# Weight chunks stored in HBM as four blocks of 128 rows of 2 KB in place of 128 rows of 8 KB

## What was changed

On the host a chunk is written as [4][128][512] floats, so that piece `a` of all partitions lies together (four blocks of 256 KB, rows of 2 KB). Before it was [128][4][512], the four pieces of a partition one behind the other (rows of 8 KB). `w_ada` is treated in the same way. The DMA's source is viewed with the partition first, so every byte lands at the same place in SBUF. Nothing else changes: the same DMAs in the same order, with the same waits.

```diff
-                ada_at[s, k] = stream("ada_used", a["w_ada"][s, k])
+                ada_at[s, k] = stream("ada_used", a["w_ada"][s, k].rearrange("a p n -> p a n"))
...
-            own_at[i] = [stream("pe_used", a[name][n, j]) for j in range(parts)]
+            own_at[i] = [stream("pe_used", a[name][n, j].rearrange("a p n -> p a n")) for j in range(parts)]
...
-                all_at[u].append(stream("pe_used", a[name][n, j]))
+                all_at[u].append(stream("pe_used", a[name][n, j].rearrange("a p n -> p a n")))
...
-                own_at[u].append(stream("pe_used", a[own_names[u][0]][own_names[u][1], j]))
+                own_at[u].append(stream("pe_used", a[own_names[u][0]][own_names[u][1], j].rearrange("a p n -> p a n")))
...
-    slabs = lambda w: whole(w.reshape(w.shape[0] // W, 4, P, w.shape[1] // W, W).transpose(3, 0, 2, 1, 4))
+    slabs = lambda w: whole(w.reshape(w.shape[0] // W, 4, P, w.shape[1] // W, W).transpose(3, 0, 1, 2, 4))
...
-        "w_ada": whole(x["w_ada"][0].reshape(KT, P, 6, 4, W)[:, :, by_use].transpose(2, 0, 1, 3, 4)),
+        "w_ada": whole(x["w_ada"][0].reshape(KT, P, 6, 4, W)[:, :, by_use].transpose(2, 0, 3, 1, 4)),
```

## The program it belongs to

```python
ada = silu(c) @ w_ada + b_ada                      # 2048 x 12288, six vectors
h = rmsnorm(x, g1) * (1 + scale1) + shift1
parts = h @ w_in                                   # 2048 x 12288: q k v | hq ff fb i hg | gate_a gate_b
A = diff_attention(q, k, v)                        # 8 heads, all 256 tokens
B = hgrn2(hq, ff, fb, i, hg)                       # 8 heads, forward and backward scan
y = sigmoid(gate_a) * (A @ w_bra) + sigmoid(gate_b) * (B @ w_brb)
x = x + gate1 * (y @ w_out)
h2 = rmsnorm(x, g2) * (1 + scale2) + shift2
qp = h2 @ w_query                                  # then top-16 of 16384 experts per head
x = x + gate2 * sum_k(gelu(h2 . u[e_k]) * gate_k * v[e_k])   # rows of 2048 from tables u and v
out = rmsnorm(x, g3)
```

## Baseline

| what | before |
|---|---|
| device time, median of 3 runs | 974.22 us (974.0 to 975.41) |
| span of the profiled execution, slowest core | 976.9 us |
| spans of the eight cores in it | 967.8 to 976.9 us |
| bytes moved per core | 323.78 MB |
| of them on the queue of the weight chunks | 253.51 MB in 35136 packets |
| mean rate over the span | 331 GB/s |
| PE / VectorE / ScalarE / GpSimd busy | 64% / 38% / 10% / 8% |

### One profiled run, no edit

How to read it: one execution, slowest core, us unless ns; L and a number is a source line. 1 busy time by engine, 2 the same in 40 slices (tenths; PEclk the granted TensorE clock), 3 DMA queues, 4 the chain that set the end, 5 groups by cost and what they waited for, 6 DMA issues and landing times.

```text
span 976.9 us, 6140 instructions; the slowest of 8 cores (967.8 to 976.9 us)
## 1 busy us (share of the span) xinstructions
PE 626.3 (64%) x2476; PEld 258.4 (26%) x2476; DVE 369.7 (38%) x396; ACT 99.4 (10%) x175; POOL 77.3 (8%) x71
## 2 busy tenths in 40 slices
PE   0240296779997899788977979977667613333235
PEld 0130242324532343234332335332124200000000
DVE  4569764344344333334433112000021194333341
ACT  0110020001101002000102223110021100000000
POOL 0000000000000000000000000000000367332300
PEclk9965589987877769888989978576557755555555
DMA  8999999999999999999999999889999899999995
GB/s 286 330 342 342 341 342 339 337 339 342 342 337 341 344 338 338 338 340 342 341 338 338 341 339 337 311 281 344 346 340 335 285 320 343 341 331 337 341 344 221
DMA packets 45676, 323.78 MB, mean 331 GB/s; under 512 B 5840, under 2 KB 5968, under 8 KB 6480
## 3 DMA queue, kind: packets, MB, share of 16 engines
q1 hardware_dynamic: 35136, 253.51, 76.5%
q0 software_dynamic: 9216, 67.11, 20.1%
q10 hardware_dynamic: 1296, 2.77, 0.8%
HBM read 323.11 MB, written 0.26 MB: 331 GB/s over the span
## 4 chain that ended last, share of the span: by engine, by line
DMA 63%; PE 26%; DVE 7%; POOL 2%; issue 1%; SPq 0%; ACT 0%; DVEq 0%; POOLq 0%
PE ps L602 14%; DMA ring<-v_dram,eidx 8%; DMA ring<-w_v_dram 8%; DMA ring<-u_dram,eidx 7%; DMA ring<-w_query_dram 6%; DMA ring<-w_ada_dram 6%; DMA ring<-w_maj_dram 6%; DMA ring<-w_i_dram 6%; DMA ring<-w_gb_dram 5%; PE ps L616 4%; DVE acc L924 4%; DMA ring<-w_min_dram 3%; DMA ring<-w_out_dram 3%; DMA ring<-w_k_dram 3%; DMA ring<-w_brb_dram 3%; PE ps L640 3%
## 5 line engine op out<-in xcount | busy, mean ns | idle before, releaser
L602 PE MATMUL ps<-ring,hT 128*128 128x512 f32 x576 | 305.0, 689 | 60.9 <-DMA ring<-w_k_dram 16.9
L924 DVE SCALAR_TENSOR_TENSOR acc<-ring,cs,acc 128x2048 f32<-128x2048 f32 x90 | 213.1, 2368 | 223.3 <-DMA ring<-w_ada_dram 221.2
L602 PEld LDWEIGHTS ps<-ring,hT 128*128 128x128 f32 x576 | 122.9, 219 | 230.5 <-issue 155.4
L894 PE MATMUL ps<-ring,fa 128*32 128x512 f32 x224 | 52.3, 1037 | 111.1 <-DMA ring<-v_dram,eidx 75.6
L616 PE MATMUL ps<-ring,hT 128*32 128x512 f32 x448 | 64.7, 664 | 9.5 <-DMA ring<-w_gb_dram 9.4
L1249 DVE CUSTOM_DVE_ANT_0 ring<-ring,h2rep 128x2048 f32<-128x2048 f32 x21 | 47.9, 2291 | 53.1 <-DMA ring<-u_dram,eidx 53.1
L640 PE MATMUL ps<-ones,acc 128*128 128x1 f32 x160 | 26.8, 302 | 57.4 <-DVE acc L924 57.4
L894 PEld LDWEIGHTS ps<-ring,fa 128*32 128x32 f32 x224 | 6.5, 143 | 156.9 <-issue 90.6
L632 PEld LDWEIGHTS ps<-consts,ps_sb 128*128 128x128 f32 x224 | 38.4, 259 | 28.4 <-issue 28.3
L632 PE MATMUL ps<-consts,ps_sb 128*128 128x32 f32 x224 | 41.6, 339 | 1.9 <-ACT qpT L556 0.9
L640 PEld LDWEIGHTS ps<-ones,acc 128*128 128x128 f32 x160 | 26.4, 262 | 60.7 <-DVE acc L924 57.9
(11 more groups left out here) (232 smaller groups left out, 316.9 us busy)
## 6 DMA issues: line engine op xcount, KB each, us to landing
ring<-w_ada_dram SPq DMA_DIRECT2D x96, 1024.0 KB, 27.1
ring<-w_ga_dram SPq DMA_DIRECT2D x16, 1024.0 KB, 24.3
ring<-w_gb_dram SPq DMA_DIRECT2D x16, 1024.0 KB, 27.3
ring<-w_out_dram SPq DMA_DIRECT2D x16, 1024.0 KB, 29.2
ring<-w_query_dram SPq DMA_DIRECT2D x16, 1024.0 KB, 28.9
ring<-w_k_dram SPq DMA_DIRECT2D x8, 1024.0 KB, 25.3
ring<-w_q_dram SPq DMA_DIRECT2D x8, 1024.0 KB, 22.2
ring<-w_v_dram SPq DMA_DIRECT2D x8, 1024.0 KB, 27.4
```

Of the source, the lines that this page charges most:

```text
L602: mm = pe.matmul(ps[t][:, :], hT[:, 4 * j + k, P * t:P * t + P], ring[:, c % RING, k, :], start=(j == 0 and k == 0), stop=(j == 3 and k == 3))
L894: mm = pe.matmul(ps[2][OWN * g:OWN * g + OWN, :], fa[:, (pair // GROUP) % 2, pair % GROUP, :], slots[n % N_SLOTS][:, W * g:W * g + W], sta ...
L924: ins = dve.scalar_tensor_tensor(d, w, cs[:, k:k + 1], d, ALU.mult, ALU.add)
```

## Forecast, written ahead of the run

The prediction took the kernel, where the change acts, to be bound by its DMA transfers at 340 to 342 GB/s. It summed 974.2 + 0, with perhaps 1 us for filling an empty ring more slowly, to 975 us, range 966 to 998 us.

## On the chip

New time over old: 1.055, so slower.

| what | before | after |
|---|---|---|
| device time, median | 974.11 us (4 runs, 973.96 to 975.41) | 1027.66 us (4 runs, 1026.78 to 1028.47) |
| ratio | | 1.055, 95% interval 1.0533 to 1.0566 |
| spans of the eight cores, profiled execution | 967.8 to 976.9 us | 1020.1 to 1026.7 us |
| packets of the weight queue | 35136 | 127296 |

The change made the kernel 5.5% slower. The work of the engines stayed the same: PE was busy for 622.7 us (626.3 before), VectorE for 367.9 us (369.7).

The account below looks back on a forecast made before the run.

Parts of the forecast that it names:

- What bounds the kernel: Weight stream: transfers bind it, sixteen DMA engines busy throughout at 340 to 342 GB/s, so only the stream's rate can move.
- Packet count: Weight queue: rows of 8 KB cut into four of 2 KB should show about 92160 packets more than its 35136.
- The limit does not look like one of address order: Weight stream: its rate holds, since gathers of 8 KB rows at random places run at the same 340 GB/s.
- The busy shares of both queues stand in proportion to their bytes, as with a limit on bytes: Both DMA queues: 0.302 and 0.300 points of busy share per MB, taken as a sign that the stream's rate holds.
- Issuing has room: SyncE: an issue takes 0.71 us; even four times that, 2.8 us, stays below the 3.07 us a chunk takes to arrive.
- The way to the other side: Weight stream: 3 ns more for each 2 KB packet adds 3%, 22 us, ending at 997 us; slower had chance 0.37.

## Looking back

### Why the prediction was wrong

The main cause of the 53.5 us is the number of packets. Each further packet that a transfer engine moves cost 53.5 us / 5760 = 9.3 ns in this kernel, since cutting 8 KB rows into four gave each of the 16 engines 92160 / 16 = 5760 more of them, in a stream that has no slack. With the 2 KB pieces of a partition put back side by side (no jumps, same packets) the kernel took 1031.0 us; with 4 KB rows (a third of the further packets, wider jumps) it took 994.7 us, 20.9 us over before.

**What bounds the kernel: right.** The forecast said that the transfers bound the weight stream, so that only its rate could matter. The rate fell from 341 to 319 GB/s; 0.212 us more for each of 240 chunks are 51 us, and the gathers, untouched, kept 341 GB/s.

**Packet count: right.** 92160 more were forecast, and 127296 - 35136 = 92160 came.

**"The limit does not look like one of address order": right.** It was read from the gathers of the experts' rows, which run as fast as the stream at random addresses. In a kernel with nothing but transfers, on all eight cores, 2 KB pieces moved at 322 GB/s when 256 KB apart, at 320 side by side and at 321 with the blocks shifted by 8 KB. The Trainium skill, "DMA: Bandwidth & Descriptors", section "Latency and other measured facts", tells of copies that ran at 103 GB/s with their partitions 4 MiB apart and at 214 with 4 KiB added to that distance. Here neighbouring partitions lie 2 to 8 KB apart and only the pieces of one partition 256 or 512 KB, so no run tests that case.

**"The busy shares of both queues stand in proportion to their bytes, as with a limit on bytes": the step that failed.** Both queues moved nearly all their bytes in rows of 8 KB, so packets and bytes stood in the same proportion too, and the two shares fit a cost per packet as well as a cost per byte. A comparison in which two quantities move together can't choose between them. With the packet size varied in the transfers-only kernel and all cores reading, the rate was 344, 335, 322 and 297 GB/s for 8, 4, 2 and 1 KB: a time that grows by 9 to 10 ns with each further packet. The forecast set this term of the sum to 0 us where the change cost 53.5.

**Issuing has room: the conclusion held, the picture did not.** The forecast allowed an issue four times 0.71 us, 2.8 us. The median issue of a `w_ada` chunk took 3.2 us, and the issues stand back to back, each about the time in which a chunk drains, while the first one took 0.43 us: SyncE appears to stand at a full queue. That looks like a new bottleneck, and the chain of waits books 14% to it, but it is an effect. With a second engine issuing half of the 2 KB chunks of the transfers-only kernel the rate stayed at 319 GB/s, and with 8 KB rows and only five chunks in flight it stayed at 344.

**The way to the other side: the mechanism was right, the size was less than half.** The forecast took a fixed cost of 3 ns for each of the four packets of a row, 12 ns a row, and ended at 997 us. (An 8 KB row holds an engine 384 ns at 341 GB/s; the forecast's 386 is a slip that changes nothing.) Measured were 0.212 us a chunk, 26.5 ns for each of the eight rows that an engine moves, and 1027.7 us, above the 998 us at which the range ended. No row of before bounded that price, and the range should have said so.

Where the cost sits is only partly settled. A lone core reads 2 KB blocks at 407 GB/s and 8 KB rows at 428, so 319 is no ceiling of one core's transfer engines. The loss of rate for each further packet is 5.3 ns alone and 9 to 10 ns with all cores reading. The time that a further packet holds its engine is 8 to 11 ns in both cases, an estimate from DMA share and rate; alone about half of that is hidden, since packets overlap more (share 1.05 at 2 KB, 1.01 at 8 KB). Why they do not overlap so with all cores reading is not shown. The Trainium skill, "HBM Reference", section "Specifications (TRN2)", says that two cores share a domain's bandwidth, about 425 GB/s for one alone and about 358 for each of two. The 428 and 344 GB/s at 8 KB agree in direction, and the measured ones are what counts here. The Trainium skill, "DMA: Bandwidth & Descriptors", section "Why small descriptors are slow (HBM only)", names two costs of a small packet, some 3 cycles on the engine's internal bus and 32 bytes of descriptor data over the fabric. That a packet costs a fixed time agrees with the 5.3 to 5.8 ns at three sizes; which of the two it is, no run here shows.

### What to carry to other kernels

In a stream that keeps the transfer engines full, lay the weights out so that each partition's row of a chunk is one unbroken run; here 8 KB rows gave 344 GB/s, 4 KB 335, 2 KB 319 to 322 and 1 KB 297 with all cores reading. Price a new layout by its packets first: further packets per engine times 9 to 10 ns, the price in the transfers-only kernel, gave the loss of all three changed kernels within 6 us. A DMA share of 1.00 or a long issue at SyncE does not name the cause: compare GB/s in stretches with and without the new rows, and vary the packet size by itself. When two quantities move together in the kernel before, such as packets and bytes, a proportion between them says nothing about which one costs.

### What the runs showed of the hardware that was not expected

- The 2 KB price was there although a lone core moves such packets at 407 GB/s, 28% over the kernel's 319. Room in one core's engines did not hide it.
- Alone, 2 KB pieces side by side in HBM (split by a gap of 32 B in SBUF) moved at 392 GB/s, 9.4 ns for each further packet, but blocks 256 KB apart at 407; with all cores reading both gave 320 to 322. What makes the 4% was not tried.
- SyncE's issue of a 1 MB chunk with 2 KB rows took 0.43 us at the start and 3.2 us (median) later: the landing time of 17.5 us means about 5.3 chunks on the way, and with 4 KB rows it was 23.0 us, some seven chunks.
